# Delta-net inverses from the odd blocks' columns and a first mixer without rotation products, in a two-block network on one core

### What does this kernel compute?

```python
def _gated_deltanet(q, k, v, gate, a, b, conv_w, a_log, dt_bias, norm_w):
    ...
    m = jnp.where(strict, jnp.einsum('nbhik,nbhjk->nbhij', kb, kc) * decay, 0.0)
    t_mat = lax.linalg.triangular_solve(eye + m, jnp.broadcast_to(eye, m.shape),
                                        left_side=True, lower=True, unit_diagonal=True)
    u_base = jnp.einsum('nbhij,nbhjv->nbhiv', t_mat, vb)
    w_mat = jnp.einsum('nbhij,nbhjk->nbhik', t_mat, kb * jnp.exp(gcum)[..., None])
    ...

def _rotate_every_two(x):
    x1 = x[..., ::2]
    x2 = x[..., 1::2]
    return jnp.stack((-x2, x1), axis=-1).reshape(x.shape)

def _xpos_rotary(x, pos):
    ...
    return x * jnp.cos(phase)[:, None, :] + _rotate_every_two(x) * jnp.sin(phase)[:, None, :]
```

### What was edited?

In the inverses, both products of a job are formed only for the columns of the odd blocks of a level (64 of the 128 of each head), and the mask and the subtraction work on these columns of `U` alone. `T` is no longer grown by products: after each level but the last, TensorE transposes the new `U` (four transposes a job, `flip_inverse`) and ScalarE copies the result from PSUM to `T`. `Z` and the level masks are half as wide.

In the first mixer, the neighbours' swap of the rotation is done by a shuffle of partitions on VectorE, with the signs in the sine table, and the eight rotation products go. The first convolution block goes to bank 6 in place of bank 0. Some of the operations on VectorE and ScalarE change order: the token-major block is scaled ahead of a weight split, one `rope` comes later, and a weight split comes ahead of the head scaling.

```diff
@@ -150,6 +150,11 @@
 def col(c, name, k=0, parts=P):
     at = COL_AT[name] + k
     return c.cols[0:parts, at:at + 1]
+
+
+def odd_blocks(t, lv):
+
+    return t.rearrange("p (b two w) -> p b two w", two=2, w=1 << lv)[:, :, 1, :]
 
 
 def heads_view(t):
...
@@ -260,13 +265,6 @@
         piece(j, yh, yl, range(HEADS), ready=ready, base=base)
 
 
-    def swap(s):
-        e.wait_ge(c.evac, s + 1)
-        if s >= 2:
-            e.wait_ge(c.rope_done, s - 1)
-        x = (m1.rq if s < HEADS else m1.rk)[:, s % HEADS, :]
-        mm(bank[4 + s % 2][:, :], m1.rotate, x, True, True).then_inc(n.give(c.swap_done), 1)
-
     take(0)
     take(1)
     first_pair()
...
@@ -279,14 +277,10 @@
         if s == 3:
             e.wait_ge(c.root_done, 1)
             root_columns(6)
-            e.wait_ge(c.mix_ready, 16 * 3)
-        if s >= 3:
-            swap(s - 3)
     take(0)
     piece(0, c.nh, c.nl, range(DK))
-    swap(5)
-    swap(6)
-    token_pieces(between={0: (7,)}, fn=swap)
+    e.wait_ge(c.mix_ready, 16 * 2)
+    token_pieces()
 
 
     steps = [(h, j) for h in range(HEADS) for j in range(TB)]
...
@@ -314,8 +308,9 @@
         mm(bank[m1.sum_bank[i % 6]][:, :], c.ones[:, :], m1.hsq[i], True, True).then_inc(n.give(c.head_summed), 1)
 
     for i in range(12):
-        take(i % 2)
-        piece(i % 2, c.nh, c.nl, range(DK))
+        j = i % 2 if i else 6
+        take(j)
+        piece(j, c.nh, c.nl, range(DK))
         if 1 <= i <= 8:
             ret_output(2 * i - 2)
             ret_output(2 * i - 1)
...
@@ -391,8 +387,10 @@
     vacate(0)
     vacate(1)
     jobs = [(lv, t) for lv in range(1, LEVELS) for t in range(TB)]
+    half = P // 2
 
     def turn(i):
+
         lv, t = jobs[i]
         if lv == 1:
             e.wait_ge(c.first_U, t + 1)
...
@@ -400,25 +398,37 @@
             e.wait_ge(c.level_done, i - TB + 1)
         if i >= 2:
             e.wait_ge(c.z_ready, i - 1)
-        four(i % 2, lambda h, o: mm(o, m1.M[:, t, hs[h]], m1.U[:, t, hs[h]], True, True)).then_inc(n.give(c.z_done), 1)
+        for h in range(HEADS):
+            done = mm(bank[i % 2][:, h * half:(h + 1) * half], m1.M[:, t, hs[h]], odd_blocks(m1.U[:, t, hs[h]], lv), True, True)
+        done.then_inc(n.give(c.z_done), 1)
 
     def grow(i):
         lv, t = jobs[i]
         e.wait_ge(c.z_ready, i + 1)
-        if i >= 3:
-            e.wait_ge(c.level_done, i - 2)
+        if i >= 2:
+            e.wait_ge(c.level_done, i - 1)
         if i == 0:
             e.wait_ge(c.first_U, TB)
-        a = 2 + 2 * (i % 3)
-        if lv < LEVELS - 1:
-            four(a, lambda h, o: mm(o, m1.Z[i % 3][:, hs[h]], m1.T[:, t, hs[h]], True, True))
-        four(a + 1, lambda h, o: mm(o, m1.T[:, t, hs[h]], m1.Z[i % 3][:, hs[h]], True, True)).then_inc(n.give(c.grown), 1)
+        if lv > 1:
+            e.wait_ge(c.T_ready, i - TB + 1)
+        for h in range(HEADS):
+            done = mm(bank[2 + i % 2][:, h * half:(h + 1) * half], m1.T[:, t, hs[h]], m1.Z[i % 3][:, h * half:(h + 1) * half], True, True)
+        done.then_inc(n.give(c.grown), 1)
+
+    def flip_inverse(i):
+        lv, t = jobs[i]
+        e.wait_ge(c.level_done, i + 1)
+        if i >= 2:
+            e.wait_ge(c.T_ready, i - 1)
+        four(4 + i % 2, lambda h, o: e.transpose(o, m1.U[:, t, hs[h]], c.ident[:, :])).then_inc(n.give(c.T_flipped), 1)
 
     for i in range(len(jobs) + 2):
         if i < len(jobs):
             turn(i)
         if i >= 2:
             grow(i - 2)
+        if 3 <= i < len(jobs) - TB + 3:
+            flip_inverse(i - 3)
 
 
     e.wait_ge(c.level_done, len(jobs))
...
@@ -834,13 +844,15 @@
 
     roots_of(6, 2, 1.0 / P)
     roots_of(8, 4, 1.0)
+    feed()
     for q in (9, 10, 11):
         silu(q)
 
 
     for i in range(9):
         if i < 8:
-            feed()
+            if i:
+                feed()
             group()
         if i < HEADS:
             act(c.sq[:, i % 2, :], c.sq[:, i % 2, :], ACT.Silu, c.rg_silu)
...
@@ -856,8 +868,14 @@
                 e.wait_ge(c.flipped, t + 1)
                 act(m1.U[:, t, :], bank[2 + t][:, :], ACT.Copy, c.first_U)
 
-
     feed()
+
+
+    for i in range((LEVELS - 2) * TB):
+        e.wait_ge(c.T_flipped, i + 1)
+        act(m1.T[:, i % TB, :], bank[4 + i % 2][:, :], ACT.Copy, c.T_ready)
+
+
     at["group"] += 8
     for t in range(1, TB):
         e.wait_ge(c.nw_done, t)
...
@@ -1181,9 +1199,11 @@
     def rope(s):
         x = (m1.rq if s < HEADS else m1.rk)[:, s % HEADS, :]
         e.wait_ge(c.evac, s + 1)
+        settle()
+        e.stream_shuffle(m1.ropes[2 + s % 2], x, [i ^ 1 for i in range(32)]).then_inc(n.give(c.vec_step), 1)
         tt(m1.ropes[s % 2], x, m1.cos, ALU.mult, c.vec_step)
-        e.wait_ge(c.swap_done, s + 1)
-        tt(m1.ropes[2 + s % 2], bank[4 + s % 2][:, :], m1.sin, ALU.mult, c.vec_step)
+        settle()
+        tt(m1.ropes[2 + s % 2], m1.ropes[2 + s % 2], m1.sin, ALU.mult, c.vec_step)
         settle()
         tt(x, m1.ropes[s % 2], m1.ropes[2 + s % 2], ALU.add, c.rope_done)
 
...
@@ -1194,14 +1214,14 @@
         scaled((m1.rq if s < HEADS else m1.rk)[:, s % HEADS, :], s % 4)
         feed()
         if s == 4:
-            e.wait_ge(c.mix_ready, 16 * 3)
+            e.wait_ge(c.mix_ready, 16 * 2)
         if s >= 4:
             rope(s - 4)
-    rope(4)
     z, az, ln = m1.z[0:64, :], m1.az[0:64, :], m1.ln[0:64, :]
     arrive()
     tt(z, bank[0][0:64, :], c.r[0:64, :], ALU.mult, c.evac)
     feed()
+    rope(4)
     e.wait_ge(c.cols_rest, 16)
     settle()
     ts(z, z, col(c, "ab_bias", parts=64), ALU.add, c.vec_step)
...
@@ -1213,14 +1233,15 @@
     rope(6)
     for w in range(RING):
         arrive()
+        if w == RING - 1:
+            e.wait_ge(c.rcol_ready, 1)
+            for t in range(TB):
+                ts(m1.rv[:, t, :], bank[t][:, :], c.rcol[:, t:t + 1], ALU.mult, c.evac)
         feed()
         if w == 0:
             rope(7)
             settle()
             clear(m1.rows[0:64, :])
-    e.wait_ge(c.rcol_ready, 1)
-    for t in range(TB):
-        ts(m1.rv[:, t, :], bank[t][:, :], c.rcol[:, t:t + 1], ALU.mult, c.evac)
 
 
     steps = [(h, j) for h in range(HEADS) for j in range(TB)]
...
@@ -1349,11 +1370,11 @@
                 scaled(c.sq[:, i % 2, :], i % 2)
             else:
                 scaled(m1.gg[:, i - HEADS, :], i % 2)
+            if i == 0:
+                for q in range(4, 12):
+                    head_scale(q)
+                settle()
             feed()
-        if i == 0:
-            for q in range(4, 12):
-                head_scale(q)
-            settle()
         if 1 <= i <= TB:
             e.wait_ge(c.rg_silu, i)
             if i == 1:
...
@@ -1386,16 +1407,15 @@
         e.wait_ge(c.z_done, i + 1)
         if i >= 3:
             e.wait_ge(c.grown, i - 2)
-        tt(heads_view(m1.Z[i % 3]), heads_view(bank[i % 2][:, :]),
-           m1.levels[:, (lv - 1) * P:lv * P].unsqueeze(1).to_broadcast([P, HEADS, P]), ALU.mult, c.z_ready)
+        half = P // 2
+        tt(heads_view(m1.Z[i % 3][:, 0:2 * P]), heads_view(bank[i % 2][:, 0:2 * P]),
+           m1.levels[:, (lv - 1) * half:lv * half].unsqueeze(1).to_broadcast([P, HEADS, half]), ALU.mult, c.z_ready)
 
     def take_grown(i):
         lv, t = jobs[i]
         e.wait_ge(c.grown, i + 1)
-        a = 2 + 2 * (i % 3)
-        if lv < LEVELS - 1:
-            tt(m1.T[:, t, :], m1.T[:, t, :], bank[a][:, :], ALU.subtract, c.vec_step)
-        tt(m1.U[:, t, :], m1.U[:, t, :], bank[a + 1][:, :], ALU.subtract, c.level_done)
+        u = odd_blocks(m1.U[:, t, :], lv)
+        tt(u, u, bank[2 + i % 2][:, 0:2 * P].rearrange("p (b w) -> p b w", w=1 << lv), ALU.subtract, c.level_done)
 
     for i in range(len(jobs) + 2):
         if i < len(jobs):
...
@@ -1900,11 +1915,11 @@
     for lv in range(LEVELS):
         a, b = i[:, None] >> lv, i[None, :] >> lv
         mask = ((a >> 1) == (b >> 1)) * (a == b + 1) * 1.0
-        levels.append(mask if lv == 0 else mask.T)
-    out["levels"] = np.concatenate(levels + [np.zeros((P, 2 * S - LEVELS * P))], 1)
+        levels.append(mask if lv == 0 else mask.T[:, (i >> lv) % 2 == 1])
+    out["levels"] = np.concatenate(levels, 1)
     angle = 1.0 / (10000.0 ** np.linspace(0.0, 1.0, P // 2, dtype=np.float32).astype(np.float64))
     phase = (np.arange(S, dtype=np.float32)[None, :] * np.repeat(angle, 2).astype(np.float32)[:, None]).astype(np.float64)
-    out["tables"] = np.concatenate([np.cos(phase), np.sin(phase)], 1)
+    out["tables"] = np.concatenate([np.cos(phase), np.where(i % 2, 1.0, -1.0)[:, None] * np.sin(phase)], 1)
     rel = np.arange(S)[None, :] - i[:, None]
     out["decay"] = np.concatenate([np.where(rel >= 0, np.exp(rel * np.log(1.0 - 2.0 ** (-5.0 - h))), 0.0) * P ** -0.5
                                    for h in range(HEADS)], 1)
...
```

More of the change, by code:

```diff
@@ L118 @@
  tap_done conv_done silu_done glu_done ah_ready al_ready
- ea_ready gates_for_act gates_logged swap_done rope_done
+ ea_ready gates_for_act gates_logged rope_done
```

(10 more changed lines are left out.)

### What did one profiled run look like?

One profiled execution on the slowest core, in us unless ns is written; L12 is line 12 of the kernel. 1 busy time (PEld: TensorE's weight loads), 2 busy tenths in 40 slices (PEclk: granted clock), 3 DMA queues, 4 the chain that ended last, 5 costly groups with the idle time before them and its releaser, 6 DMA issues.

```text
span 1926.4 us, 21854 instructions
## 1 busy us (share of the span) xinstructions
PE 1879.7 (98%) x8620; PEld 1524.3 (79%) x8620; DVE 1222.0 (63%) x1748; ACT 797.4 (41%) x1286; POOL 0.2 (0%) x4
## 2 busy tenths in 40 slices
PE   8999899999999999999999999999999899999999
PEld 6766689788888888766788888887888688888887
DVE  5665666477777543567767777435888667777521
ACT  4136520454434333354544444324566544444311
POOL 0000000000000000000000000000000000000000
PEclk9999999999999999999999999999999999999999
DMA  6211110132322223211332222232111032223222
GB/s 229 86 57 55 55 33 2 39 126 98 99 99 96 91 96 101 97 39 33 94 101 97 99 99 93 93 99 87 55 55 44 11 110 99 98 99 99 90 95 79
DMA packets 48791, 160.21 MB, mean 83 GB/s; under 512 B 5544, under 2 KB 6184, under 8 KB 48560
## 3 DMA queue, kind: packets, MB, share of 16 engines
q1 hardware_dynamic: 48688, 158.80, 24.8%
HBM read 156.68 MB, written 2.10 MB: 82 GB/s over the span
## 4 chain that ended last, share of the span: by engine, by line
PE 91%; ACT 4%; DVE 3%; issue 1%; DMA 0%; SPq 0%; ACTq 0%; DVEq 0%
PE bank L166 91%; ACT mixer_arena L656 2%; ACT wh L656 1%; DVE mixer_arena L1066 1%; DVE mixer_arena L1074 1%; PE bank L544 0%; DVE wl L1066 0%; ACT L656 0%; DMA raw<-in_w_in 0%; ACT conf_diag_l L656 0%; ACT conf_diag_h L656 0%; ACT even_arena L656 0%; DVE sq L1066 0%; PE bank L377 0%; DVE mixer_arena L1070 0%
## 5 line engine op out<-in xcount | busy, mean ns | idle before, releaser
L656 ACT ACTIVATE wh<-raw 128x1024 fp32r<-128x1024 f32 (+2 forms) x310 | 308.7, 998 | 749.9 <-PE bank L166 740.3
L166 PE MATMUL bank<-nh,wh 128*128 128x512 f32 x1520 | 603.0, 397 | 11.6 <-DVE nl L1074 8.3
L166 PE MATMUL bank<-nh,wl 128*128 128x512 f32 x1520 | 593.4, 390 | 0.0
L166 PE MATMUL bank<-nl,wh 128*128 128x512 f32 x1520 | 593.2, 390 | 0.0
L1066 DVE TENSOR_TENSOR wl<-raw,wh 128x1024 fp32r<-128x1024 f32 (+2 forms) x310 | 355.9, 1148 | 264.9 <-ACT wh L656 264.2
L166 PEld LDWEIGHTS bank<-nh,wh 128*128 128x128 f32 x1520 | 286.5, 189 | 79.3 <-DVE wl L1066 9.1
L166 PEld LDWEIGHTS bank<-nl,wh 128*128 128x128 f32 x1520 | 286.6, 189 | 62.3 <-issue 3.8
L166 PEld LDWEIGHTS bank<-nh,wl 128*128 128x128 f32 x1520 | 286.2, 188 | 60.2
L166 PE MATMUL bank<-ff_yh,wh 128*128 128x512 f32 x528 | 205.4, 389 | 0.0
L166 PE MATMUL bank<-ff_yl,wh 128*128 128x512 f32 x528 | 205.4, 389 | 0.0
L166 PE MATMUL bank<-ff_yh,wl 128*128 128x512 f32 x528 | 205.4, 389 | 0.0
(11 more groups left out here) (191 smaller groups left out, 1785.0 us busy)
## 6 DMA issues: line engine op xcount, KB each, us to landing
raw<-in_ff_a_up SPq DMA_DIRECT2D x44, 512.0 KB, 3.2
raw<-in_ff_b_up SPq DMA_DIRECT2D x44, 512.0 KB, 3.3
raw<-in_ff_c_up SPq DMA_DIRECT2D x44, 512.0 KB, 3.3
raw<-in_w_in SPq DMA_DIRECT2D x32, 512.0 KB, 3.3
raw<-in_pw SPq DMA_DIRECT2D x24, 512.0 KB, 3.3
raw<-in_even_in SPq DMA_DIRECT2D x16, 512.0 KB, 3.2
raw<-in_ff_a_down_a SPq DMA_DIRECT2D x8, 512.0 KB, 3.2
raw<-in_ff_a_down_b SPq DMA_DIRECT2D x8, 512.0 KB, 3.2
```

The costliest lines, as they stand in the source:

```text
L166: return e.matmul(out, lhsT, rhs, start=start, stop=stop, skip_group_check=True)
L656: return e.activation(out, in_, func, **kw).then_inc(n.give(sem), 1)
```

### How long did it take before?

| what | us |
|---|---|
| median of 3 runs (1927.23 to 1929.57) | 1928.84 |
| the profiled execution, its own time | 1928.18 |
| its span in the profile | 1926.4 |
| TensorE (PE) busy, share of the span | 1879.7 (98%) |
| weight loads of TensorE (PEld) busy | 1524.3 (79%) |
| VectorE (DVE) busy | 1222.0 (63%) |
| ScalarE (ACT) busy | 797.4 (41%) |
| chain that ended last: PE, ACT, DVE | 91%, 4%, 3% |

### What happened to the run time?

Run time went down by 1.7%.

| what | before | after |
|---|---|---|
| median of 4 runs, us | 1928.03 (1927.16 to 1929.57) | 1895.05 (1893.81 to 1897.07) |
| ratio to before, 95% interval | | 0.9829 [0.9812, 0.9846] |
| span of the profiled execution, us | 1926.4 | 1895.3 |

The kernel is 33 us faster; the two profiled executions differ by 31.1 us, as that of the changed kernel was the slowest of its four (1897.07 us).

A forecast was written before the change was run, and what follows sets the result against it. The prediction took TensorE to bound the kernel where the change acts. Inverses 9, rotations 6.9 and the token block wait 3.2 summed to 19 us less, to 1910 us; it predicted 1909 us, range 1892 to 1917.

The forecast's parts named there:

- Inverses, forecast 9 us: Inverse stage: 20 TensorE records in place of 24 in 20 jobs, 80 x 0.11 = 9 us less.
- The prediction's rival: Inverse stage: columns set the pace after all, products halve and 20 us more go, near 1890 us; no chance given.
- Rotations, forecast 6.9 us: First mixer: eight rotations leave TensorE, each having pushed the next product by 0.86 us, so 6.9 us less.
- The wait of 3.2 us for the scaled token block: First mixer: this TensorE wait goes, 3.2 us less, as the next block takes another bank.
- the 5.8 us for VectorE ahead of the chunks stays: First mixer: the 5.8 us wait for VectorE ahead of the chunks stays, so the sum takes nothing off for it.
- The feared stalls of TensorE at each transposed block: Inverse stage: in-order TensorE stalls for subtraction and copy, 1.4 us a job, 28 us over 20 jobs, 1938 us; slower 0.03.

### Why was the prediction right on the direction and the range, and wrong on one wait?

The prediction gave 1909 us (1892 to 1917), faster; it took 1895.05 us against 1928.03 us. Its sum was 19 us and the profiled executions differ by 31.1 us. Of the 12 us that the sum lacks, 7.9 us are a wait that it took to stay, 1.6 us the inverses and 3.2 us mostly half clock at other places; the rotations gave 0.9 us less than their term. So the time fell into the range, 3 us above its lower end, by the width of the range and not by the sum.

- **The main cause of the measured outcome** is less work and less waiting on TensorE, which sets the end, at four places of the first mixer: the inverse stage, 10.6 us shorter; a wait ahead of the first chunk products, 7.9 us with the clock lost behind it; the eight rotation products, 6.0 us; and the wait for the scaled token block, 3.4 us. Together they are 27.9 us of the 31.1 us.
- **Inverses, forecast 9 us, measured 10.6 us.** The prediction counted TensorE's f32 records, 20 in place of 24 a job, and left their columns out; it took the pace from one-column products, eight records in 0.96 us. That reasoning held. With 20 records a job in place of 24 the period fell from 24 x 0.112 = 2.68 us to 2.18 us. With the products over all 128 columns again and the transposes kept, the stage was only 1.7 us longer, so the transposes in place of the second products carried 9 us of the 10.6 us and the halved columns 1.7 us. These are about the 1.6 us by which the term was too small: a record of the narrower products took 0.108 us against 0.112 us. The Trainium skill ("TensorE: Matmul & The Clock Gate", section "LDWEIGHTS (loading the stationary operand)") says that a weight load goes by its columns and not by its rows: "A 32×128 weight load takes the same time as a 128×128 weight load"; the trace agrees, with 0.11 us a record for weights of 8 rows and 0.108 to 0.112 us for weights of 128 rows.
- **The prediction's rival, that columns set the pace and halving them takes 20 us more off, to near 1890 us, has the time that lies nearer, and is wrong.** The total would have confirmed it; the inverse stage, 10.6 us shorter and not some 29 us, and the 1.7 us that full columns cost refute it.
- **Rotations, forecast 6.9 us, measured 6.0 us.** The products cost what was forecast: a projection block that took 6.34 us with a rotation took 5.44 us without. But two of them had covered VectorE's eviction of the block ahead of the token block, and without them TensorE waits 0.9 us there. The sum had no term for that.
- **The wait of 3.2 us for the scaled token block went as forecast**, with 3.4 us, but the reason given is only a part. The prediction put it down to the next block's other PSUM bank. With that block in the old bank again, only 1.0 us of the 3.4 us came back, as VectorE now scales the token block ahead of a weight split. Whether the other bank alone would have been enough was not run. The next stretch was 1.8 us shorter, since the granted clock there was 0.79 over 8 us before and 1.00 after. That was mostly luck: with the old order of the first mixer and the 3.2 us wait kept, two kernels had no half clock there either (6.80 and 6.82 us for the stretch that took 8.43 us).
- **The step that failed: "the 5.8 us for VectorE ahead of the chunks stays".** TensorE's wait ahead of the first chunk transposes fell to 0.2 us, and the stretch lost 7.9 us, 2.3 us of it by the half clock behind the wait, for which the prediction had no term. The prediction put the wait down to VectorE and took it as unchanged; the diff's move had been read as a weight split placed ahead of the head scalings, which on VectorE is the order of the kernel before. The eight scalings do last 5 us, but VectorE had been idle for 4.31 us ahead of them, at a weight split whose rounded half ScalarE made only behind a table load and three SiLUs. The change lets the scalings pass that split on VectorE and the rounding pass the SiLUs on ScalarE. With both orders put back, the wait of 5.8 us and the 7.9 us were back; with these two orders alone added to the old kernel, the wait fell to 0.2 us, the stretch lost 7.9 us, and the kernel took 1917.64 us against 1928.94 us. With VectorE's order alone put back, ScalarE's new order still in place, only 2.5 us of the 7.9 us came back. The Trainium skill ("TensorE: Matmul & The Clock Gate", section "Architectural detail: the array is 16× 32×32, not 1× 128×128") calls ScalarE's and VectorE's queues strict first-in, first-out; the trace agrees, with scalings whose roots were ready by 210.24 us and which started at 215.35 us, behind the split.
- **The feared stalls of TensorE at each transposed block, 1.4 us a job and 1938 us in all, did not come.** TensorE was busy throughout the 37 us from 263 to 300 us, beside 10.2 us of ScalarE's copies and 14.4 us of VectorE.

What stays open: the inverses alone in the old kernel took 14.5 us off, 4 us more than their stage lost in the whole change, which half clock elsewhere would explain but no trace shows; and the half-clock periods in the second block, which come and go between kernels, were not made to appear or vanish.

### What carries over to other kernels?

A wait put down to an engine's work should be followed one instruction further: if the engine was itself idle just ahead, at an operation that nobody needs yet, an exchange of two lines in its queue can be worth nearly as much as a faster algorithm (here 7.9 us against 10.6 us). In a stage of small f32 products that TensorE fills, count records: fewer of them help (9 us here), narrower ones little (1.7 us). A product that goes may have covered an eviction, as two of the rotations did. And where half clock costs 1.7 us or nothing at places that the change does not touch, compare stretches between the same instructions, not totals.

### What did the runs show of the hardware that was not expected?

- Periods of half clock fell in the second block in some kernels and not in others, and they moved totals as much as the parts under study: the part behind the inverses, identical work, took 4.5 us less with the two orders alone than before.
- The same wait of TensorE was followed by half clock in some kernels and not in others. A wait of 2.3 us ahead of the tenth convolution block stands in all eight profiles, and half clock follows it in four; two waits of 1.3 and 1.1 us close together in the second block stand in all eight, and half clock follows in five; the wait of 3.2 us stands in three, and half clock follows in one. Behind the wait of 5.8 us ahead of the chunk products it followed in all three.
- A shuffle of 128 x 512 f32 on VectorE costs hardly more than a plain operation, here in the lines of VectorE from 35 to 86 us of the changed kernel (busy us, mean ns of one, idle before):

```profile
L1084 DVE TENSOR_TENSOR mixer_arena<-mixer_arena 128x512 f32<-128x512 f32 x24 | 16.5, 687 | 0.5
...
L1203 DVE STREAM_SHUFFLE mixer_arena<-mixer_arena 128x512 f32<-128x512 f32 x8 | 5.9, 737 | 0.1
```
